# A hybrid SSD and stick-breaking layer on eight cores: the sums over later keys as four 64x64 products in place of one 128x128 product for each head

### Which function is being tuned?

```python
D_MODEL, BATCH, SEQ, CHUNK = 1024, 8, 2048, 64
SSD_HEADS, SSD_HEAD_DIM, SSD_GROUPS, SSD_STATE, SSD_CONV = 16, 64, 2, 128, 4
SB_HEADS, SB_HEAD_DIM, SB_BLOCK = 16, 64, 128
...
def stick_breaking(q, k, v):
    bsz, L, H, Dh = q.shape
    scale = Dh ** -0.5
    outs = []
    for blk in range(L // SB_BLOCK):
        q0 = blk * SB_BLOCK
        kend = q0 + SB_BLOCK
        logits = jnp.einsum('bqhd,bkhd->bhqk', q[:, q0:kend], k[:, :kend]).astype(jnp.float32) * scale
        qi = q0 + jnp.arange(SB_BLOCK)[:, None]
        ki = jnp.arange(kend)[None, :]
        mask = ki < qi
        log_fail = jnp.where(mask, jax.nn.log_sigmoid(-logits), 0.0)
        between = lax.cumsum(log_fail, axis=3, reverse=True) - log_fail
        w = jnp.where(mask, jnp.exp(jax.nn.log_sigmoid(logits) + between), 0.0)
        outs.append(jnp.einsum('bhqk,bkhd->bqhd', w.astype(v.dtype), v[:, :kend]))
    return jnp.concatenate(outs, axis=1)


def hybrid_layer(x, norm_pre, w_in, b_gate, conv_w, conv_b, dt_bias, a_log, d_skip,
                 ssd_norm, w_ssd_proj, w_sb_proj, w_out, norm_post):
    bsz, L, _ = x.shape
    h = rmsnorm(x, norm_pre)
    proj = jnp.einsum('bld,de->ble', h, w_in)
    z_ssd, xbc, dt_raw, q, k, v, z_sb, gates = jnp.split(proj, _split_points(), axis=-1)

    xbc = lax.conv_general_dilated(
        xbc, conv_w[:, None, :], window_strides=(1,), padding=[(SSD_CONV - 1, 0)],
        dimension_numbers=('NWC', 'WIO', 'NWC'), feature_group_count=CONV_DIM) + conv_b
    xbc = jax.nn.silu(xbc)
    xs, bm, cm = jnp.split(xbc, [SSD_INNER, SSD_INNER + SSD_GROUPS * SSD_STATE], axis=-1)
    dt = jax.nn.softplus(dt_raw.astype(jnp.float32) + dt_bias.astype(jnp.float32))
    a = -jnp.exp(a_log.astype(jnp.float32))
    y = ssd_scan(xs.reshape(bsz, L, SSD_HEADS, SSD_HEAD_DIM).astype(jnp.float32), dt, a,
                 bm.reshape(bsz, L, SSD_GROUPS, SSD_STATE).astype(jnp.float32),
                 cm.reshape(bsz, L, SSD_GROUPS, SSD_STATE).astype(jnp.float32),
                 d_skip.astype(jnp.float32))
    y = y.reshape(bsz, L, SSD_INNER).astype(x.dtype)
    y = gated_group_rmsnorm(y, z_ssd, ssd_norm, SSD_GROUPS)
    y_ssd = jnp.einsum('ble,ed->bld', y, w_ssd_proj)

    o = stick_breaking(q.reshape(bsz, L, SB_HEADS, SB_HEAD_DIM),
                       k.reshape(bsz, L, SB_HEADS, SB_HEAD_DIM),
                       v.reshape(bsz, L, SB_HEADS, SB_HEAD_DIM)).reshape(bsz, L, SB_INNER)
    y_sb = jnp.einsum('ble,ed->bld', o * jax.nn.silu(z_sb), w_sb_proj)

    g = jax.nn.sigmoid(gates + b_gate)
    g_ssd, g_sb = jnp.split(g, [D_MODEL], axis=-1)
    merged = g_ssd * y_ssd + g_sb * y_sb
    out = jnp.einsum('bld,de->ble', merged, w_out)
    return x + rmsnorm(out, norm_post)


def setup_inputs(seed: int = 0) -> dict:
    key = jax.random.key(seed)
    ks = jax.random.split(key, 16)
    f32 = jnp.float32
    x = jax.random.normal(ks[0], (BATCH, SEQ, D_MODEL), f32)
    norm_pre = 1.0 + 0.05 * jax.random.normal(ks[1], (DEPTH, D_MODEL), f32)
    w_in = jax.random.normal(ks[2], (DEPTH, D_MODEL, IN_COLS), f32) * D_MODEL ** -0.5
    b_gate = 0.02 * jax.random.normal(ks[3], (DEPTH, N_BRANCH * D_MODEL), f32)
    conv_w = jax.random.normal(ks[4], (DEPTH, SSD_CONV, CONV_DIM), f32) * SSD_CONV ** -0.5
    conv_b = 0.02 * jax.random.normal(ks[5], (DEPTH, CONV_DIM), f32)
    u = jax.random.uniform(ks[6], (DEPTH, SSD_HEADS), f32)
    dt0 = jnp.exp(u * (math.log(0.1) - math.log(0.001)) + math.log(0.001))
    dt_bias = dt0 + jnp.log(-jnp.expm1(-dt0))
    a_log = jnp.log(jax.random.uniform(ks[7], (DEPTH, SSD_HEADS), f32, 1.0, 16.0))
    d_skip = 1.0 + 0.05 * jax.random.normal(ks[8], (DEPTH, SSD_HEADS), f32)
    ssd_norm = 1.0 + 0.05 * jax.random.normal(ks[9], (DEPTH, SSD_INNER), f32)
    w_ssd_proj = jax.random.normal(ks[10], (DEPTH, SSD_INNER, D_MODEL), f32) * SSD_INNER ** -0.5
    w_sb_proj = jax.random.normal(ks[11], (DEPTH, SB_INNER, D_MODEL), f32) * SB_INNER ** -0.5
    w_out = jax.random.normal(ks[12], (DEPTH, D_MODEL, D_MODEL), f32) * D_MODEL ** -0.5
    norm_post = 1.0 + 0.05 * jax.random.normal(ks[13], (DEPTH, D_MODEL), f32)
    return {"x": x, "norm_pre": norm_pre, "w_in": w_in, "b_gate": b_gate,
            "conv_w": conv_w, "conv_b": conv_b, "dt_bias": dt_bias, "a_log": a_log,
            "d_skip": d_skip, "ssd_norm": ssd_norm, "w_ssd_proj": w_ssd_proj,
            "w_sb_proj": w_sb_proj, "w_out": w_out, "norm_post": norm_post}
```

### What does the change do?

Before, `cum` is one product for each head: 128 keys of `spt` against a 128x128 triangle, two products for a block. After, it is two products for each head, of 64 keys against a 64x64 triangle each, so that a block has four, each in its own quarter of the array (rows 0 to 63 or 64 to 127, columns 0 to 63 or 64 to 127): the first head in the two quarters on the diagonal, the second head in the other two. For that the second head's `spt` holds the two halves of a block's keys in exchanged order, which phase 0 brings about: `qk` of phase 0 is now four products of 64 rows and 64 columns instead of two of 64 rows and 128 columns, and the mask of phase 0 has an exchanged half for the second head. `qk` of phase 1, the value products and all ScalarE instructions are as before. The carried sums are kept for every 64 keys: `fold_sums` has as many products of the same size, with 32 rows of sums used instead of 16, and they are written into rows 63 and 127 of a block. So the DMAs from `carry` to `spt` are 8 where they were 4, and 4 where there was 1 more. The constants are loaded in two smaller pieces (512 columns each instead of 768), and the fold matrix is twice as wide.

```diff
--- before.py
+++ after.py
@@ -16,8 +16,9 @@
 EPS = 1e-6
 C_ZSSD, C_XBC, C_DT, C_Q, C_K, C_V, C_ZSB, C_G = 0, 1024, 2560, 2576, 3600, 4624, 5648, 6672
 
-NCONST = 6
-(CI_ID, CI_LE, CI_GT, CI_ONES, CI_NEGGE, CI_MASKM) = range(6)
+NCONST = 7
+NCF = 4
+(CI_LE, CI_GT, CI_ONES, CI_ID, CI_NEGGE, CI_MASKM, CI_MASKS) = range(7)
 NXB = 8
 NSLOT = 18
 NWT = 6
@@ -33,14 +34,17 @@
     ones = np.ones((128, 128), np.float32)
     negge = -(a[:, None] >= a[None, :]).astype(np.float32)
     maskm = np.where(a[:, None] >= a[None, :], 0.0, 3.0e38).astype(np.float32)
-    return np.concatenate([ident, le, gt, ones, negge, maskm], axis=1)
+    masks = np.concatenate([maskm[64:], maskm[:64]], axis=0)
+    return np.concatenate([le, gt, ones, ident, negge, maskm, masks], axis=1)
 
 
 def make_fold():
 
-    k, c, j = np.arange(128)[:, None, None], np.arange(16)[None, :, None], np.arange(32)[None, None, :]
-    f = (j < c) | ((j == c) & (k == 127))
-    return f.astype(np.float32).reshape(128, 512)
+    k, a, c, j = (np.arange(128)[:, None, None, None], np.arange(2)[None, :, None, None],
+                  np.arange(16)[None, None, :, None], np.arange(32)[None, None, None, :])
+    own = 2 * c + (k // 64 + a) % 2
+    f = (j < own) | ((j == own) & (k % 64 == 63))
+    return f.astype(np.float32).reshape(128, 1024)
 
 
 class Sig:
@@ -493,7 +497,7 @@
     convw_d = din("convw_pc", [128, 48])
     convb_d = din("convb_pc", [128, 12])
     hv_d = din("headvec_bc", [128, 48])
-    fold_d = din("fold", [128, 512])
+    fold_d = din("fold", [128, 1024])
     y_d = nc.dram_tensor("y", [L, D], F32, kind="ExternalOutput").ap()
     cs_dr = nc.dram_tensor("cs_rows", [256, 128], F32).ap()
     sz_dr = nc.dram_tensor("sz_rows", [L, 1024], BF16).ap()
@@ -514,14 +518,14 @@
     def sb(name, shape, dt=F32):
         return nc.alloc_sbuf_tensor(name, list(shape), dt)
 
-    cf = sb("cf", [128, NCONST * 128], F32)
-    cb = sb("cb", [128, NCONST * 128], BF16)
+    cf = sb("cf", [128, NCF * 128], F32)
+    cb = sb("cb", [128, (NCONST - NCF + 1) * 128], BF16)
 
     def CF(i):
         return cf[:, i * 128:(i + 1) * 128]
 
     def CB(i):
-        return cb[:, i * 128:(i + 1) * 128]
+        return cb[:, (i - CI_ID) * 128:(i - CI_ID + 1) * 128]
 
     npre = sb("npre", [128, 8])
     bgate = sb("bgate", [128, 16])
@@ -545,7 +549,7 @@
         vtok.append(sb("vtok%d" % i, [128, NT, 256], BF16))
     dkeep = sb("dkeep", [128, 2, NT, 16])
     exa = sb("exa", [128, 3, NT, 16])
-    fold = sb("fold_c", [128, 16, 32], BF16)
+    fold = sb("fold_c", [128, 2, 16, 32], BF16)
     zraw = [qT[0][:, 1024 * a:1024 * a + 1024].bitcast(F32) for a in range(2)]
     zraw += [kT[0][:, 1024 * a:1024 * a + 1024].bitcast(F32) for a in range(2)]
     zraw += [vtok[0][:, 4 * a:4 * a + 4, :].bitcast(F32).rearrange("p a b -> p (a b)") for a in range(4)]
@@ -879,9 +883,17 @@
             for k, (c, q0, o) in enumerate(T["segs"]):
                 for a_ in range(2):
                     pr = slice(64 * a_, 64 * a_ + 64)
-                    ins = e.matmul(ps[b0 + a_][:, o:o + 512 - q0], lhsT=kT[par][pr, c * 128:(c + 1) * 128],
-                                   rhs=qT[par][pr, Q * 512 + q0:(Q + 1) * 512], start=opens and k == 0,
-                                   stop=T["ph"] == 0 or not opens, skip_group_check=True)
+                    if T["ph"] == 1:
+                        ins = e.matmul(ps[b0 + a_][:, o:o + 512 - q0], lhsT=kT[par][pr, c * 128:(c + 1) * 128],
+                                       rhs=qT[par][pr, Q * 512 + q0:(Q + 1) * 512], start=opens and k == 0,
+                                       stop=not opens, skip_group_check=True)
+                        continue
+                    for r_ in range(2):
+                        kh = (r_ + a_) % 2
+                        ins = e.matmul(ps[b0 + a_][64 * r_:64 * r_ + 64, o:o + 512 - q0],
+                                       lhsT=kT[par][pr, c * 128 + 64 * kh:c * 128 + 64 * kh + 64],
+                                       rhs=qT[par][pr, Q * 512 + q0:(Q + 1) * 512], start=k == 0, stop=True,
+                                       skip_group_check=True)
             if T["ph"] == 0 or not opens:
                 ins.then_inc(*logits.up(T["n"]))
 
@@ -896,10 +908,13 @@
             pe.wait_ge(*weighed.at(X["n"]))
             if X["i"] >= 0:
                 pe.wait_ge(*masked.at(X["n"]))
-            pe.wait_ge(*d_carry[carry_of(T)].at((T["hp"], T["Q"], 3 if T["part"] else 4)))
+            pe.wait_ge(*d_carry[carry_of(T)].at((T["hp"], T["Q"], "last")))
             for a_ in range(2):
-                ins = e.matmul(ps[b0 + a_][:, q0:512], lhsT=CB(CI_NEGGE), rhs=sap[:, a_, :], start=opens, stop=not opens,
-                               skip_group_check=True)
+                for r_ in range(2):
+                    ro = 1 - r_ if a_ else r_
+                    rows, outs = slice(64 * r_, 64 * r_ + 64), slice(64 * ro, 64 * ro + 64)
+                    ins = e.matmul(ps[b0 + a_][outs, q0:512], lhsT=CB(CI_NEGGE)[rows, rows], rhs=sap[rows, a_, :], start=opens,
+                                   stop=not opens, skip_group_check=True)
             if not opens:
                 ins.then_inc(*logits.up(T["n"]))
 
@@ -922,7 +937,7 @@
                         continue
                     for a_ in range(2):
                         x = 2 * a_ + half_
-                        ins = e.matmul(ps[4][32 * x:32 * x + 32, lo - 256 * half_:256], lhsT=fold[:, c, :],
+                        ins = e.matmul(ps[4][32 * x:32 * x + 32, lo - 256 * half_:256], lhsT=fold[:, a_, c, :],
                                        rhs=spt[:, T["slot"], a_, o + lo - q0:o + hi - q0], start=i == (1 if half_ == 0 else 3),
                                        stop=T["closes"], skip_group_check=True)
             if T["closes"]:
@@ -1472,9 +1487,13 @@
                 dst = sp_ap(T) if T["ph"] == 0 else wtb[n % NWT][:, :, T["q0"]:512]
                 dve.wait_ge(*weighed.at(n))
                 w = 128 * len(T["segs"])
+                if T["ph"] == 0:
+                    mk = cb[:, (CI_MASKM - CI_ID) * 128:(CI_MASKM - CI_ID + 2) * 128].rearrange("p (a q) -> p a q", a=2).unsqueeze(2)
+                else:
+                    mk = CB(CI_MASKM).unsqueeze(1).unsqueeze(1)
                 e.tensor_tensor(out=dst[:, :, 0:w].rearrange("p a (s q) -> p a s q", q=128),
                                 in0=dst[:, :, 0:w].rearrange("p a (s q) -> p a s q", q=128),
-                                in1=CB(CI_MASKM).unsqueeze(1).unsqueeze(1).to_broadcast([128, 2, w // 128, 128]),
+                                in1=mk.to_broadcast([128, 2, w // 128, 128]),
                                 op=ALU.min).then_inc(*masked.up(n))
 
         def folded(seq):
@@ -1483,7 +1502,7 @@
                     hp, Q, k = T["hp"], T["Q"], carry_of(T)
                     dve.wait_ge(*filled[4].at(("fold", hp, Q, T["c"])))
                     if (hp, Q) not in ((0, 3), (0, 0)):
-                        dve.wait_ge(*d_carry[k].at(carry_before(hp, Q) + (3 if k == 2 else 4,)))
+                        dve.wait_ge(*d_carry[k].at(carry_before(hp, Q) + ("last",)))
                     ins = e.tensor_copy(out=carry[k][:], in_=ps[4][:, 0:256])
                     if T["c"]:
                         ins.then_inc(*part_out.up((hp, Q)))
@@ -1606,7 +1625,7 @@
 
         unit_of = {u.key: u for u in P.units}
         e.memset(mhalf[:], -0.5).then_inc(*half.up(0))
-        e.dma_start(out=cb[:], in_=cst_d).then_inc(*d_cb.up(0, 16))
+        e.dma_start(out=cb[:], in_=cst_d[:, CI_ID * 128:NCONST * 128]).then_inc(*d_cb.up(0, 16))
         e.dma_start(out=wz[:, 0:4, 0:512], in_=w_in_v[:, 0:4, 0:512]).then_inc(*d_wz0a.up(0, 16))
         e.dma_start(out=wz[:, 4:8, 0:512], in_=w_in_v[:, 4:8, 0:512]).then_inc(*d_wz0.up(0, 16))
         for i in range(3):
@@ -1628,7 +1647,7 @@
                 pool.wait_ge(*filled[proj_bank(3, 3)].at(("xp", 3, 3)))
                 e.dma_start(out=wst[0][:], in_=w_in_v[:, :, C_XBC + 1024:C_XBC + 1536]).then_inc(*d_wst[0][0].up(("xw", 2), 16))
             elif i == 7:
-                e.dma_start(out=fold[:].rearrange("p c j -> p (c j)"), in_=fold_d).then_inc(*d_fold.up(0, 16))
+                e.dma_start(out=fold[:].rearrange("p a c j -> p (a c j)"), in_=fold_d).then_inc(*d_fold.up(0, 16))
                 pool.wait_ge(*filled[proj_bank(7, 3)].at(("xp", 7, 3)))
                 item_load(0)
                 item_load(1)
@@ -1748,7 +1767,7 @@
         for x in F.z_at[NT - 1]:
             z_store(x, 0)
         e.dma_start(out=hv[:], in_=hv_d).then_inc(*d_hv.up(0, 16))
-        e.dma_start(out=cf[:], in_=cst_d).then_inc(*d_cf.up(0, 16))
+        e.dma_start(out=cf[:], in_=cst_d[:, 0:NCF * 128]).then_inc(*d_cf.up(0, 16))
         e.dma_start(out=bgate[:], in_=bgate_d).then_inc(*d_bgate.up(0, 16))
         for x in F.z_rest:
             z_store(x, 0)
@@ -1825,11 +1844,21 @@
                     for x in range(4):
```

(18 more changed lines are left out.)

### Where does the old version spend its time?

The page is one execution under the profiler, slowest core; times in us unless marked ns, Lnnn a source line. Parts: engine busy times, 40 slices in busy tenths (PEclk is TensorE's granted clock), DMA queues, the critical chain, the costliest instruction groups (busy, mean ns, idle before and its releaser), DMA issues.

```text
span 1238.3 us, 23154 instructions; the slowest of 8 cores (1229.6 to 1238.3 us)
## 1 busy us (share of the span) xinstructions
PE 1139.0 (92%) x7611; PEld 489.4 (40%) x7748; DVE 715.1 (58%) x1131; ACT 811.8 (66%) x920; POOL 119.1 (10%) x201
## 2 busy tenths in 40 slices
PE   2899999998899999899998999999899999999997
PEld 1445454533334333344333344333234444444443
DVE  2448886557766775677577666766623323232366
ACT  4626874599899899889888998998954212121232
POOL 2300001001000001001000000000012111100023
PEclk9999999999999999999999999999899999999999
DMA  9765358614122313132211322131049833631833
GB/s 222 174 103 83 68 116 168 118 53 81 50 57 76 77 42 69 60 91 50 65 60 42 80 73 71 42 87 59 20 111 247 85 35 35 73 46 18 268 124 153
DMA packets 135651, 109.97 MB, mean 89 GB/s; under 512 B 86928, under 2 KB 116080, under 8 KB 135536
## 3 DMA queue, kind: packets, MB, share of 16 engines
q1 hardware_dynamic: 70752, 83.99, 22.0%
q0 software_dynamic: 64784, 24.48, 18.3%
HBM read 103.94 MB, written 28.44 MB: 107 GB/s over the span
## 4 chain that ended last, share of the span: by engine, by line
PE 81%; issue 6%; DVE 5%; ACT 5%; DMA 3%; POOL 1%; DVEq 0%; ACTq 0%; POOLq 0%; SPq 0%
PE ps L882 11%; PE ps L901 10%; PE ps L1025 9%; PE ps L746 8%; PE ps L696 6%; PE ps L967 5%; PE ps L1010 4%; PE ps L1040 4%; PE ps L1017 4%; PE ps L742 4%; PE ps L710 3%; PE ps L990 3%; PE ps L925 2%; DMA wz<-w_in 2%; ACT wtb L1179 2%
## 5 line engine op out<-in xcount | busy, mean ns | idle before, releaser
L1179 ACT ACTIVATE wtb<-ps 128x1024 bf16<-128x1024 f32 (+1 forms) x288 | 266.5, 977 | 40.7 <-PE ps L901 29.5
L1179 ACT ACTIVATE spt<-ps 128x1024 bf16<-128x1024 f32 (+1 forms) x288 | 271.7, 976 | 23.2 <-PE ps L882 16.3
L882 PE MATMUL ps<-qT,kT 64*128 64x512 bf16 (+3 forms) x1280 | 195.9, 353 | 9.8 <-ACT spt L1179 4.7
L901 PE MATMUL ps<-spt,cb 128*128 128x512 bf16 (+1 forms) x537 | 147.9, 370 | 13.8 <-issue 4.3
L1206 ACT ACTIVATE gs<-ps,bgate 128x512 f32<-128x512 f32 x64 | 43.9, 688 | 171.4 <-PE ps L1025 171.4
L746 PE MATMUL ps<-hT,wst 128*128 128x512 bf16 x476 | 132.5, 387 | 8.8 <-ACT wtb L1179 6.3
L1548 DVE TENSOR_TENSOR tt<-ps,gs 128x512 f32<-128x512 f32 x64 | 44.2, 692 | 150.7 <-ACT gs L1206 150.7
L1025 PE MATMUL ps<-hT,wst 128*128 128x512 bf16 x500 | 114.4, 379 | 0.6
L882 PEld LDWEIGHTS ps<-qT,kT 64*128 64x128 bf16 x1280 | 49.6, 93 | 157.0 <-issue 150.5
L1304 DVE SCALAR_TENSOR_TENSOR acc<-xraw,convw,acc 128x2048 f32<-128x2048 f32 x36 | 84.6, 2349 | 5.0 <-ACT acc L1082 2.5
L967 PE MATMUL ps<-wtb,vtok 128*64 128x512 bf16 (+3 forms) x640 | 86.3, 358 | 0.6 <-ACT wtb L1179 0.6
(11 more groups left out here) (145 smaller groups left out, 1423.8 us busy)
## 6 DMA issues: line engine op xcount, KB each, us to landing
seg<-cs_rows SPq DMA_DIRECT2D x32, 512.0 KB, 3.8
wst<-w_in POOLq DMA_DIRECT2D x32, 256.0 KB, 5.8
wst<-w_in POOLq DMA_DIRECT2D x5, 1024.0 KB, 12.9
region<-x SPq DMA_DIRECT2D x8, 512.0 KB, 14.2
xmore<-x SPq DMA_DIRECT2D x8, 512.0 KB, 14.6
sz_rows<-zst SPq DMA_DIRECT2D x32, 128.0 KB, 4.4
xs_rows<-xst SPq DMA_DIRECT2D x16, 256.0 KB, 3.2
xsc<-xs_rows SPq DMA_DIRECT2D x16, 256.0 KB, 2.8
```

The source lines that it names most:

```text
L882: ins = e.matmul(ps[b0 + a_][:, o:o + 512 - q0], lhsT=kT[par][pr, c * 128:(c + 1) * 128], rhs=qT[par][pr, Q * 512 + q0:(Q + 1) * 512], sta ...
L901: ins = e.matmul(ps[b0 + a_][:, q0:512], lhsT=CB(CI_NEGGE), rhs=sap[:, a_, :], start=opens, stop=not opens, skip_group_check=True)
L1179: e.activation(out=dst, in_=psall[:, b0:b0 + 2, q0:512], func=fn).then_inc(*weighed.up(n))
```

### How fast was the old version?

| what | us |
|---|---|
| time, median of 2 runs (1239.0 and 1240.1) | 1239.55 |
| the profiled execution, its own time | 1239.88 |
| its span on the slowest core, core 4 (other cores 1229.6 to 1236.8) | 1238.3 |
| busy over the span: PE / PEld / DVE / ACT / POOL | 1139.0 / 489.4 / 715.1 / 811.8 / 119.1 |
| from 230 to 907 us, where the attention stage lies (677 us): PE / DVE / ACT busy | 626.01 / 454.88 / 605.39 |
| from 508 to 524 us, within one phase 1: PE / ACT busy | 15.68 / 14.90 |
| from 526.6 to 540 us, within one phase 0: PE / ACT busy | 12.73 / 12.12 |
| granted TensorE clock of the whole execution, core 4 | 0.989 |

### What happened to the run time?

The edit cost 1.0% of the run time.

| what | before | after |
|---|---|---|
| time, us (median; lowest to highest) | 1239.21 (1239.0 to 1240.1, 6 runs) | 1252.08 (1250.81 to 1254.19, 7 runs) |
| ratio to before, 95% interval | | 1.0104 [1.0091, 1.0116] |
| span of the profiled execution, slowest core | 1238.3, core 4 | 1250.5, core 2 |
| granted TensorE clock, that core | 0.989 | 0.974 |
| busy: PE / DVE / ACT | 1139.0 / 715.1 / 811.8 | 1123.5 / 715.9 / 807.9 |

The account below looks back on a forecast made before the run. ScalarE was taken as the floor: its two exponentials need 2.05 us of a phase 1 group, level with TensorE's 2.06. Sum: 1239.5 - 15 (sums) + 6 (logits 5, carry DMAs 1) = 1230.5; predicted 1230 us, range 1218 to 1243.

Parts of the forecast that it names:

- mostly off the path; I count 1 us: Carry DMAs into `spt`: doubled, they take more time on their queue, mostly off the critical path; 1 us of loss.
- The sums: Phase 1, sums over later keys: four quarters at once cut a two-block group's sums from 0.97 to about 0.55 us; gain 15 us.
- some 50 us of work taken from TensorE: Attention stage: the faster sums take some 50 us of work from TensorE over 288 blocks; ScalarE's idle time bounds the gain.
- ScalarE needs 2.05 us for its two exponentials ... the two are level: Phase 1, group of two blocks: TensorE needs 2.06 us, ScalarE 2.05, so faster TensorE only closes small gaps.
- The 2 us counted for the narrow exponentials: Start of a phase 1: of 15.7 us ScalarE idle ahead of the narrow exponentials, 2 us counted as gain.
- The logits of phase 0: Phase 0: four products instead of two cost an estimated 0.02 us more for a block, 5 us over 288 blocks.
- The named way to the other side: Phase 0 quarter products don't overlap, 0.1 us more a block; late carries delay phase 1's first sums; 29 more, 13 less, 1256 us.

### Why was the prediction wrong?

The prediction was 1230 us, range 1218 to 1243, from 15 us of gain in the sums, 5 us of loss in the logits of phase 0 and 1 us for the doubled carry DMAs. Measured were 1252.08 us against 1239.21, 1.0% slower.

**The main cause: the issues of the carry DMAs on SyncE's queue.** The change raised them from 224 to 512, and each holds the queue for about 0.67 us (eight of them 5.87 us), so that one after the other they make the carried sums late. TensorE waited 36.6 us for them, where it had not waited at all. With the same products and the same transfers, but half of the DMAs issued from GpSimd (called two queues below), the kernel took 1221.6 us, a ratio of 0.9866 to before where the change had 1.0104: the one queue costs 2.4% of 1239 us, 30 us. (The half on GpSimd's queue also no longer stands behind the loads of the SSD chunks in SyncE's; no run takes that apart.) The reverse holds as well: the old kernel with only its issues doubled took 1265.9 us against 1238.6, with 38.4 us of the same wait. With half of the carried sums left out, 320 issues on one queue, the wait was 2.8 us.

**The step that failed: "mostly off the path; I count 1 us" for the carry DMAs.** The term counted at 1 us measured 27 us in the old kernel with doubled issues and 30 us between the change and the two queues. The queue's time was never set against the moment at which the first sum that needs the carries is due. The trace of before had what was needed: an issue takes 0.67 us, and a closing (the writing of a query tile's complete sums) had five of them at most, done at 466.73 us in one place, 3.7 us behind the copy of the sums. With twelve a closing takes 9 us, and one pair of query tiles has 32 issues instead of 14, 21 us of queue instead of 9 in some 42 us. In one phase 1 the last closing began at 470.91 us, 3 us behind the copy because the loads of an SSD chunk stood ahead of it in the queue, and held the queue to 480.02; the last DMA landed at 481.55, and TensorE had been ready for the sum for 3.0 us. The Trainium skill, in "Perfetto Trace Analysis", section "DMA Instruction — HWDGE (DVE, Sync)", says that the profiled window of a DMA instruction ends when its descriptors are generated and the sequencer is free for the next instruction, and that the movement of the data isn't in it; the trace agrees: the last DMA's window ends at 480.02 us, and it lands 1.5 us later. The queue view thus has to be read as occupied time of an issuer, with a landing behind it.

**Where the lateness bit.** The attention goes over two pairs of query tiles, (3, 0) and (2, 1), each with a phase 0 that makes the sums and a phase 1 that uses them. Of the 22 waits, eight (15.8 us) are at the first sums of a phase 1 of (3, 0); they lengthened phase 0 of (3, 0), which ends on these sums, from 140.8 to 156.5 us over seven pairs of heads. Against the two queues this is 14.1 us, of which 8.2 come back, as phase 1 of (3, 0) then takes 166.2 us and not 174.4. The other 14 waits (20.8 us) are in phase 1 of (2, 1) or at its start, and seven of them (14.5 us) at the first sums of its second tile, which come 11 blocks behind the start. With two queues these phases took 165.8 us and with the late carries 188.3, a loss of 22.5 us, the larger part of the 30. In phase 1 of (3, 0), where 15 blocks lie ahead of the second tile, no wait came behind the first sums.

**The sums: mechanism right, size too small.** Forecast were 0.55 us for the sums of a group instead of 0.97; measured 0.56. The Trainium skill's "TensorEngine Tiling (Array Packing)", section "Tiling Modes", says that different tiles can load weights and multiply in parallel; the trace agrees, a group of two blocks fell from 2.06 to 1.65 us. The gain on the time was forecast as 15 us; as an estimate, if the effects add up, it is 22 us, give or take 4: the two queues took 1.34% less than before, and the quarter logits that they have too cost 0.41% when put alone into the old kernel, together 1.75% of 1239 us. The prediction also had some 50 us of work taken from TensorE, which stand in no term of its sum; 0.42 us for two blocks would be 60 us over 288 blocks of full width, and the busy time of these sums fell by 41 us, from 147.9 to 107.2. The step that was off is "ScalarE needs 2.05 us for its two exponentials ... the two are level". An exponential of 128x1024 lasts 1.02 us, but consecutive ones overlap when their input is ready: with two queues nine ran in 8.08 us, 0.90 us each. So ScalarE could do a group in 1.8 us or less, and TensorE set its 2.06 us. The rows of before already had it: 245 exponentials of 1.025 us each are 251 us, but ScalarE was busy with them for 239.4. The Trainium skill, "ScalarE: Activation LUTs", section "Step-by-step: what each stage is for", states one element per cycle for each lane once the pipe is full, measured there as 0.833 ns an element; the trace agrees roughly, 0.90 us for 1024 are 0.88 ns an element. That shows in both parts of ScalarE's line for the 256 wide exponentials: the idle time ahead of them fell from 24.9 to 9.4 us with two queues, and the time in which they kept ScalarE busy, which the prediction took as fixed, from 250.0 to 243.4, together 22 us. The 2 us counted for the narrow exponentials at the start of a phase 1 did not come: 15.8 us idle before, 15.5 with two queues; at the start of phase 1 TensorE's products that add up the sums wait for the masks, 14.1 us before and 13.8 with two queues.

**The logits of phase 0: right.** Forecast 5 us (0.02 us over 288 blocks, which is 5.8); four products instead of two, alone in the old kernel, cost a ratio of 1.0041 [1.0019, 1.0063], 5 us. The three terms, 30 us more for the queue, 22 less for the sums and 5 more for the logits, add up to the 13 us lost, but no check lies in that, since the 30 and the 22 are both taken against the two queues. With the 27 us of the old kernel with doubled issues the sum is 10 of the 13 us.

**The named way to the other side** had two halves: quarter products of phase 0 that do not overlap, and late carries. The first is refuted: a block's four products take 0.34 us to the next weight load where two took 0.33, not 0.1 us more. The second was the outcome, but it had no price of its own: the 29 us named there are 0.1 us over 288 blocks, all of them for the first half. That its 1256 us lie near the measured 1252 is luck.

**The lower clock follows from the waits.** The changed kernel's granted clock was 0.974 on the slowest core, before 0.989. With half of the DMAs on GpSimd's queue it was back at 0.988, with all quarter products in place; in the old kernel with doubled issues, which has none of them, it was 0.980. What of the 30 us is the slower clock behind the waits, and what the waits themselves, no run separates.

### What carries over to other kernels?

A DMA has two costs that are read in different places: its transfer, and the time that it holds the queue that issues it. When a change multiplies small DMAs, add up the issues of each burst (here twelve, which held the queue for 9.1 us), put the landing behind it (here 1.5 us), and set the sum against the time between the producer and the first consumer; spreading the same DMAs over two issuing engines was worth 2.4% here. When an engine seems level with another because mean length times count fills the time, look at a stretch in which its input is ready: the pitch there (0.90 us for a length of 1.02) shows that it can go faster than the lengths say, and its floor is there or lower. Here the busy time of the group (239.4 us for 245 of 1.025) said so too.

### What did the runs show of the hardware?

Small DMAs from SBUF to SBUF of 0.5 to 4 KB held SyncE's queue for 0.51 to 1.69 us, 0.67 in the median; with half of them issued from GpSimd, those took 0.51 us in the median, and landed 1.6 us from the issue in the median (up to 6.6). Nine exponentials of 128x1024, each 1.02 us long alone, ran in 8.08 us. Eight products of 64x64 and 512 columns in four quarters took 0.56 us with their weight loads, where four of 128x128 had taken 0.97.

One wait of 4.83 us shows TensorE's clock. The stretches of the changed kernel (length, then busy time of PE, PEld, DVE, ACT, POOL, then granted clock, DMA share and GB/s):

```profile
591.00:594.00 3.00, 1.58 (x26) 0.56 (x22) 3.00 (x5) 1.81 (x3) 1.82 (x2) 1.00 0.50 43
594.00:597.00 3.00, 0.00 (x0) 0.00 (x0) 1.82 (x5) 0.00 (x0) 0.00 (x0) 0.72 1.66 226
597.00:600.00 3.00, 2.26 (x23) 0.93 (x25) 0.16 (x1) 0.99 (x1) 0.00 (x0) 0.50 0.53 160
600.00:603.00 3.00, 3.00 (x15) 0.85 (x14) 1.58 (x4) 2.31 (x4) 0.00 (x0) 0.64 0.03 6
603.00:606.00 3.00, 3.00 (x26) 0.81 (x26) 1.94 (x4) 2.74 (x4) 0.00 (x0) 1.00 0.01 1
```

TensorE stood for 4.83 us up to 597.41; the clock fell within that to half, 1.2 GHz, was still there up to 600 us while TensorE worked again, rose in the next 3 us, and was full, 2.4 GHz, from 603 us. So such a wait for a DMA is paid for a second time. The Trainium skill, "TensorE: Matmul & The Clock Gate", Part 1, has it that the throttled clock is the default and activity releases it; this stretch agrees. In this wait, the longest, the last carry DMA has 4.07 us from its issue to its landing in the chain of waits, where the one at 478.69 us has 2.86, while the DMA engines moved 226 GB/s, most of it other loads. The second longest wait, 4.47 us up to 828.58, lies beside such traffic too, 214 GB/s from 825 to 828 us; no run tests whether the traffic is the cause.

```profile
593.21 4.07 DMA spt<-carry
```
